# Normalised features handed to TensorE one block at a time, with consecutive blocks in different PSUM banks

**Profile.** The page is one execution under the profiler, slowest core; times in us unless marked ns, Lnnn a source line. Parts: engine busy times, 40 slices in busy tenths (PEclk is TensorE's granted clock), DMA queues, the critical chain, the costliest instruction groups (busy, mean ns, idle before and its releaser), DMA issues.

```text
span 1598.8 us, 23363 instructions
## 1 busy us (share of the span) xinstructions
PE 1433.2 (90%) x9300; PEld 1084.5 (68%) x9300; DVE 850.1 (53%) x1163; ACT 739.6 (46%) x874; POOL 32.3 (2%) x32
## 2 busy tenths in 40 slices
PE   7999888666666677999999999999999999999998
PEld 7989632111121122888889888888888889888887
DVE  4667422121121122866666876666766666876665
ACT  5565333212212213755555664444755555664444
POOL 0033000000000000000000000000000000000000
PEclk9999999989899889999999999999999999999999
DMA  7644999999999999665555356553665555356652
GB/s 237 196 159 163 403 415 427 428 428 427 428 427 428 428 428 370 227 204 190 184 161 182 106 183 196 194 189 117 227 204 189 184 162 181 106 185 197 193 187 79
DMA packets 164101, 400.39 MB, mean 250 GB/s; under 512 B 5768, under 2 KB 136248, under 8 KB 151608
## 3 DMA queue, kind: packets, MB, share of 16 engines
q1 hardware_dynamic: 164008, 399.30, 68.1%
q10 hardware_dynamic: 16, 0.01, 0.0%
HBM read 398.23 MB, written 1.06 MB: 250 GB/s over the span
## 4 chain that ended last, share of the span: by engine, by line
PE 68%; DMA 22%; DVE 4%; ACT 3%; issue 2%; another core or an unknown queue 0%; SPq 0%; DVEq 0%; ACTq 0%
PE ps L1024 20%; PE ps L1028 10%; DMA work<-w_expert_down 6%; DMA work<-w_expert_gate 6%; PE ps L657 6%; PE ps L658 6%; PE ps L659 6%; PE ps L918 3%; DMA ring<-w_expert_up 3%; DMA work<-w_expert_up 3%; DMA ring<-w_expert_down 3%; PE ps L632 3%; PE ps L634 3%; PE ps L633 3%; PE ps L645 1%
## 5 line engine op out<-in xcount | busy, mean ns | idle before, releaser
L2009 DVE TENSOR_TENSOR wl_sb<-raw_sb,wh_sb 128x2048 fp32r<-128x2048 f32 x162 | 371.1, 2292 | 165.0 <-ACT wh_sb L1465 164.9
L1024 PE MATMUL ps<-xT_both,wh_sb 128*128 128x512 f32 x1408 | 352.9, 393 | 5.0 <-DVE xT_both L1672 4.7
L1465 ACT ACTIVATE wh_sb<-raw_sb 128x2048 fp32r<-128x2048 f32 x162 | 309.1, 1909 | 55.9 <-PE ps L634 53.3
L1024 PEld LDWEIGHTS ps<-xT_both,wh_sb 128*128 128x128 f32 x1408 | 255.3, 189 | 54.8 <-DVE xT_both L1672 7.6
L1028 PEld LDWEIGHTS ps<-xT_both,wl_sb 128*128 128x128 f32 x1408 | 191.5, 190 | 13.5
L1028 PE MATMUL ps<-xT_both,wl_sb 128*128 128x256 f32 x1408 | 195.7, 282 | 0.0
L918 PE MATMUL ps<-ring,work 128*32 128x512 f32 x832 | 114.2, 678 | 54.8 <-DMA ring<-w_expert_up 26.5
L657 PE MATMUL ps<-wh_sb,hidh_sb 128*128 128x512 f32 x384 | 150.6, 392 | 0.7 <-DVE wl_sb L2009 0.7
L658 PE MATMUL ps<-wl_sb,hidh_sb 128*128 128x512 f32 x384 | 149.9, 390 | 0.0
L1475 ACT ACTIVATE xT_sb<-ps 128x512 f32<-128x512 f32 x88 | 52.5, 596 | 209.9 <-PE ps L1028 209.9
L659 PE MATMUL ps<-wh_sb,hidl_sb 128*128 128x512 f32 x384 | 149.5, 389 | 0.0
(11 more groups left out here) (320 smaller groups left out, 2009.9 us busy)
## 6 DMA issues: line engine op xcount, KB each, us to landing
raw_sb<-ffn_gate SPq DMA_DIRECT2D x44, 1024.0 KB, 5.3
raw_sb<-ffn_up SPq DMA_DIRECT2D x44, 1024.0 KB, 5.3
raw_sb<-ffn_down SPq DMA_DIRECT2D x44, 1024.0 KB, 4.9
ring<-w_expert_gate SPq DMA_DIRECT2D x20, 2048.0 KB, 48.5
ring<-w_expert_up SPq DMA_DIRECT2D x16, 2048.0 KB, 49.8
ring<-w_expert_down SPq DMA_DIRECT2D x16, 2048.0 KB, 49.6
work<-w_expert_up SPq DMA_DIRECT2D x13, 2048.0 KB, 48.8
work<-w_expert_down SPq DMA_DIRECT2D x13, 2048.0 KB, 49.6
```

What stands on the lines that cost most here:

```text
L1024: pe.matmul(bank(2 * r + n).rearrange("p (m s) -> p m s", m=2), w_h[:, k, n * P:n * P + P], xT_hl[:, :, k, :], start=k == 0, stop=False, s ...
L1465: nc.scalar.activation(wh[j], raw[j], ACT.Copy).then_inc(sem["w_hi"], 1)
L2009: dve.tensor_tensor(wl[j], raw[j], wh[j].bitcast(F32), ALU.subtract).then_inc(raw_free[j], 1)
```

**Starting point.**

| what | value |
|---|---|
| median of 3 runs | 1601.12 us (1600.18 to 1601.91) |
| the profiled execution | 1600.63 us |
| its span | 1598.8 us |
| busy: PE, DVE, ACT | 1433.2 us (90%), 850.1 us (53%), 739.6 us (46%) |
| PE's share of the chain that ended last | 68% (DMA 22%, DVE 4%, ACT 3%) |
| PE's idle time before the first products of an FFN (line 1024), released by line 1672 | 4.7 us in 4 waits |
| PE's idle time before the first products of the mixer (line 632), released by line 1672 | 1.0 us in 2 waits |

**Reference program.**

```python
def rms_norm_2(x, g, eps=RMS_EPS):
    xf = x.astype(jnp.float32)
    y = xf * lax.rsqrt(jnp.mean(xf * xf, axis=-1, keepdims=True) + eps)
    return (y * g.astype(jnp.float32)).astype(x.dtype)

def swiglu(x, w_gate, w_up, w_down):
    return (jax.nn.silu(x @ w_gate) * (x @ w_up)) @ w_down

for l in range(DEPTH_2):                                   # 2
    h = x + 0.5 * swiglu(rms_norm_2(x, ffn1_norm[l]), ffn1_gate[l], ffn1_up[l], ffn1_down[l])   # D_FF 2816
    u = rms_norm_2(h, mix_norm[l])
    z = u @ w_in[l]
    ...
    h = h + jnp.concatenate([y_da, y_sc, y_lru], axis=-1) @ w_out[l]
    x = h + 0.5 * swiglu(rms_norm_2(h, ffn2_norm[l]), ffn2_gate[l], ffn2_up[l], ffn2_down[l])
```

**Patch.** Semaphores count blocks instead of pairs, and blocks are placed so that consecutive ones lie in different banks. At the start and at the mixer entries block k goes to bank k % 4 (`OVER_FOUR`), and the mixer's first two pieces are taken in banks 6 and 7. At the FFN entries (`TWO_FREE`) blocks 0 to 5 are turned first; blocks 6 and 7 are turned into the places of blocks 2 and 3, by PE in the midst of the first gate products, ahead of those of blocks 4 and 5. ACT waits for DVE's low part of blocks 2 and 3 before it reads blocks 4 and 5. The order of `hi` and `lo` on ACT and DVE is left as it was.

```diff
+        TWO_FREE = [(0, 0), (1, 0), (2, 0), (3, 0), (2, 1), (3, 1), (2, 0), (3, 0)]
+        PAIRS, FIRST_SIX = [(0, 1), (2, 3), (4, 5), (6, 7)], [(0,), (1,), (2, 4), (3, 5)]
+        def placed(place, b, k):
+
+            n, half = place[k]
+            return bank(b + n)[:, half * S:half * S + S]
...
             def turn_x(b, t):
-                for k in range(KD):
-                    mm = pe.matmul(bank(b + k // 2)[:, (k % 2) * S + t * P:(k % 2) * S + t * P + P],
-                                   x[:, t, k * P:k * P + P], diag[:, t, :], start=True, stop=True)
-                    if t == TT - 1 and k % 2:
+                for k in (0, 4, 1, 5, 2, 6, 3, 7):
+                    mm = pe.matmul(placed(OVER_FOUR, b, k)[:, t * P:t * P + P], x[:, t, k * P:k * P + P], diag[:, t, :],
+                                   start=True, stop=True)
+                    if t == TT - 1 and k >= 4:
                         mm.then_inc(sem["xnT_ps"], 1)
...
+            def turned(place, t, ks):
+
+                for k in ks:
+                    mm = pe.transpose(placed(place, 0, k)[:, t * P:t * P + P], x[:, t, k * P:k * P + P], ident)
+                return mm
+
+            def turn_raw(n, place, banks):
                 pe.wait_ge(sem["x_act"], 2 * n - 1)
-                turned(0, range(KD))
+                for ks in banks:
+                    turned(place, 0, ks)
                 pe.wait_ge(sem["x_act"], 2 * n)
-                turned(1, range(KD // 2))
-                pe.wait_ge(sem["x_dve"], n)
-                turned(1, range(KD // 2, KD))
+                for ks in banks:
+                    if max(ks) >= KD // 2:
+                        pe.wait_ge(sem["x_dve"], n)
+                    turned(place, 1, ks).then_inc(sem["xnT_ps"], 1)
...
-                        if fresh is not None and f == 0 and k % 2 == 0:
-                            pe.wait_ge(sem["xT_lo"], fresh + k // 2 + 1)
+                        if fresh is not None and f == 0:
+                            pe.wait_ge(sem["xT_lo"], fresh + k + 1)
...
                     if fresh is not None:
-                        for n, k in ((0, 0), (0, 1), (0, 2), (0, 3), (1, 0), (1, 1), (1, 2), (1, 3), (0, 4), (1, 4), (0, 5), (1, 5),
-                                     (0, 6), (1, 6), (0, 7), (1, 7)):
-                            if n == 0 and k % 2 == 0:
-                                pe.wait_ge(sem["xT_lo"], fresh + k // 2 + 1)
-                            long(n, k)
+                        for k in range(KD):
+                            pe.wait_ge(sem["xT_lo"], fresh + k + 1)
+                            if k in (4, 5):
+                                for t in range(TT):
+                                    mm = turned(TWO_FREE, t, [k + 2])
+                                mm.then_inc(sem["xnT_ps"], 1)
+                            long(0, k)
+                            if k == 0:
+                                pe.wait_ge(sem["xT_lo"], fresh + 2)
+                            long(1, k)
...
-                feats(0, 0, XT1 + 14 * L + 4)
-                feats(1, 1)
+                feats(0, 6, XT1 + XT2 * L + KD)
+                feats(1, 7)
                 feats(2, 2)
                 feats(3, 3)
+                feats(4, 0)
                 pe.wait_ge(sem["z2_0"], L + 1)
-                feats(4, 0)
...
+            def norm(n, weight, part, place, xT_hi=xTh, b=0):
+
+                for k in range(KD):
+                    act.wait_ge(sem["xnT_ps"], n + (k % 4 if place is OVER_FOUR else k if k < 4 else k - 2) + 1)
+                    if place is OVER_FOUR and k >= 4:
+                        act.wait_ge(sem["xT_lo"], part + k - 3)
+                    if place is TWO_FREE and k in (4, 5):
+                        act.wait_ge(sem["xT_lo"], part + k - 1)
+                    nc.scalar.activation(xT_hi[:, k, :], placed(place, b, k), ACT.Copy, scale=weight[:, k:k + 1])\
+                        .then_inc(sem["xT_hi"], 1)
...
+            def norm(n, weight, part, place, parts=(xTh, xTl), b=0):
+
+                for k in range(KD):
+                    dve.wait_ge(sem["xT_hi"], part + k + 1)
+                    dve.scalar_tensor_tensor(parts[1][:, k, :], placed(place, b, k), weight[:, k:k + 1], parts[0][:, k, :].bitcast(F32),
+                                             ALU.mult, ALU.subtract).then_inc(sem["xT_lo"], 1)
```

More of the change, by code:

```diff
@@ L441, in two_blocks @@
         W1 = W1_IN + len(O1_ROWS)
-        XT1 = 8
+        XT1, XT2, TURNS1, TURNS2 = KD + 4, 3 * KD + 2, 8, 16
+        OVER_FOUR = [(k % 4, k // 4) for k in range(KD)]
+        TWO_FREE = [(0, 0), (1, 0), (2, 0), (3, 0), (2, 1), (3, 1), (2, 0), (3, 0)]
+        IN_PAIRS = [(k // 2, k % 2) for k in range(KD)]
+        PAIRS, FIRST_SIX = [(0, 1), (2, 3), (4, 5), (6, 7)], [(0,), (1,), (2, 4), (3, 5)]
+        def placed(place, b, k):
+            n, half = place[k]
+            return bank(b + n)[:, half * S:half * S + S]
         NLEV = len(LEVELS)
@@ L641, in tokens3 @@
                     for k in range(KD):
-                        if fresh is not None and t == 0 and k % 2 == 0:
-                            pe.wait_ge(sem["xT_lo"], fresh + k // 2 + 1)
+                        if fresh is not None and t == 0:
+                            pe.wait_ge(sem["xT_lo"], fresh + k + 1)
                         to, ts = bank(b + t)[:, c0:c0 + FS], slice(t * P, t * P + P)
@@ L790, in project1 @@
                 k, last = O1_ROWS[i] // P, i == len(O1_ROWS) - 1
-                pe.wait_ge(sem["xT_lo"], 5 + i)
+                pe.wait_ge(sem["xT_lo"], KD + 1 + i)
                 left, w = (x1h[:, k:k + 2, :], x1l[:, k:k + 2, :]), parts1(W1_IN + i)
@@ L833, in _ @@
             pe.wait_ge(sem["z_hg"], 1)
-            pe.wait_ge(sem["xT_lo"], 6)
+            pe.wait_ge(sem["xT_lo"], KD + 2)
             residual(0)
@@ L844, in _ @@
             project1(3)
-            turn_raw(1)
+            turn_raw(1, IN_PAIRS, PAIRS)
             router_at = ONE["router"][0]
@@ L1083, in _ @@
                 unused(1)
-                turn_raw(3 * L + 2)
-                ffn(L, 0, XT1 + 14 * L, sem["acc_done"])
+                turn_raw(3 * L + 2, TWO_FREE, FIRST_SIX)
+                ffn(L, 0, XT1 + XT2 * L, sem["acc_done"])
                 turn_norm(3 * L + 3)
@@ L1184, in _ @@
                 values2(3)
-                pe.wait_ge(sem["xT_lo"], XT1 + 14 * L + 9)
+                pe.wait_ge(sem["xT_lo"], XT1 + XT2 * L + 2 * KD + 1)
                 project3(13, [0])
@@ L1189, in _, with norm_router @@
                 project3(14, [0]).then_inc(sem["half_done"], 1)
-                pe.wait_ge(sem["xT_lo"], XT1 + 14 * L + 10)
+                pe.wait_ge(sem["xT_lo"], XT1 + XT2 * L + 2 * KD + 2)
                 project3(13, [1]).then_inc(used[buf_mix(13)], 1)
                 project3(14, [1]).then_inc(sem["acc_done"], 1)
-                turn_raw(3 * L + 4)
-                ffn(L, 1, XT1 + 14 * L + 10, sem["stage_done"])
+                turn_raw(3 * L + 4, TWO_FREE, FIRST_SIX)
+                ffn(L, 1, XT1 + XT2 * L + 2 * KD + 2, sem["stage_done"])
         @block.scalar
         def _(act):
-            def norm(n, weight, part=None, xT_hi=xTh, b=0):
-                to = xT if part is None else xT_hi
-                for k in range(4 if part is None else KD):
+            def norm_router():
+                for k in range(4):
                     if k % 2 == 0:
[L1204 to L1210, removed]
+                        act.wait_ge(sem["xnT_ps"], 4 + k // 2 + 1)
+                    nc.scalar.activation(xT[:, k, :], placed(IN_PAIRS, 0, k), ACT.Copy, scale=one_f("norm2")[:, k:k + 1])\
+                        .then_inc(sem["xT_act"], 1)
+            def norm(n, weight, part, place, xT_hi=xTh, b=0):
[7 more added lines that the diff above has]
+                        .then_inc(sem["xT_hi"], 1)
             def squares(t, ns, of):
@@ L1362, in _ @@
             hi1(0)
-            norm(0, one_f("norm1"), 0, x1h, 4)
+            norm(0, one_f("norm1"), 0, OVER_FOUR, x1h, 4)
             hi1(1)
@@ L1429, in _ @@
             keep(1, LEFT, bank(6))
-            norm(1, one_f("norm2"))
+            norm_router()
             squares(1, LEFT, bank(6))
@@ L1508, in _ @@
                 act.wait_ge(sem["prm_ready"], L + 1)
-                norm(3 * L + 2, pf("norm0"), XT1 + 14 * L)
+                norm(TURNS1 + TURNS2 * L, pf("norm0"), XT1 + XT2 * L, TWO_FREE)
                 hi(buf(0, UP), nth(L, 0, UP, 0))
@@ L1531, in _ @@
                 update(3 * L + 3, NE + 3 * L + 2, (sem["acc_done"], 2 * L + 2))
-                norm(3 * L + 3, pf("norm1"), XT1 + 14 * L + 4)
+                norm(TURNS1 + TURNS2 * L + 6, pf("norm1"), XT1 + XT2 * L + KD, OVER_FOUR)
                 hi_mix(2)
@@ L1536, in _ @@
                 act.wait_ge(sem["tb_done"], 1)
-                nc.scalar.activation(scbc.rearrange("p c s -> p (c s)"), bank(0, 2), ACT.Copy).then_inc(sem["z2_0"], 1)
```

(18 more changed lines are left out.)

**Predicted.** PE was taken to set the time behind the experts, through its stalls at four FFN and two mixer entries. +4.0 us at the FFN entries and -0.8 us at the mixer gave +3.2 us: 1604.3 us, range 1600.0 to 1607.0.

**After the run.** About level: a run takes 0.26% more time than it did.

The changed kernel takes 1605.18 us (median of 10 runs, 1603.88 to 1606.54) against 1601.08 us before (10 runs in the same comparison): a ratio of 1.0026, with a 95% interval of 1.0018 to 1.0034. It is slower by 4.1 us. The profiled execution took 1604.19 us, with a span of 1602.4 us, 3.6 us longer than the one before.

The account below looks back on a forecast made before the run.

Parts of the forecast that it names:

- The first product starts sooner: FFN entries: DVE starts after one ACT block instead of two; first product near 1407.9 instead of 1408.85.
- Little of that survives on PE: FFN entries: four transposes move between products and late blocks hold PE; first sixteen products end only 0.3 us sooner.
- ACT comes late to the up weights: FFN entries: ACT's eighth block ends near 1411.7, so the up weights start about 1411.5 instead of following 1409.91.
- The up products start about 1.0 us later at each entry: Four FFN entries: up weights ready near 1415.8, PE free near 1414.5; +4.0 us in all.
- The mixer gains: Two mixer entries: DVE paces the first products and starts one block sooner, about 0.4 us twice; -0.8 us.
- Nothing is given back later: Behind the FFN entries: the following steps have slack and PE bounds them, so none of the loss is recovered.
- The gain at the start is lost: Kernel start: whatever the new handover gains there is hidden behind the experts' loads; no size given.
- The way to the other side: FFN entries: up weights still in time through early late transposes or faster blocks; 1599 us; faster by over 0.2%: 0.14.
- the rival account (PE's broken products): FFN entries, from the experiments: PE's own transposes among products, block waits and late blocks cost the time; no chance given.

**Why the prediction was right, and which terms were mis-sized.**

The prediction was 1604.3 us, slower by 3.2 us; the measurement was 1605.18 us, slower by 4.1 us. The main cause is the one that it named. Every operand here has a high part, made by ACT, and a low part, made by DVE from the high part. At each of the four FFN entries ACT came 1.65 to 2.02 us later to the weights of the second product (the up weights), because two of the eight feature blocks were turned only in the midst of the first products. The slack before those weights were needed was 0.51 to 0.55 us. At the last entry their low part was ready at 1414.20, and the first weight load of the up products before was this line:

```profile
1414.75 1.70 PEld L1024 LDWEIGHTS ps<-xT_both,wh_sb 128*128 128x128 f32 x8
```

So PE stood still for them about 1.0 us at each entry, 3.9 us in all; before, it did not wait for them at all. Counted from the first weight load of the transposes, in us:

| FFN entry | ACT later at the up weights | slack before | up products' first weight load later |
|---|---|---|---|
| first layer, first | 1.69 | 0.51 | 1.17 |
| first layer, second | 1.67 | 0.54 | 1.12 |
| second layer, first | 2.02 | 0.51 | 1.49 |
| second layer, second | 1.65 | 0.55 | 1.10 |

At each entry the lateness less the slack is the loss, within 0.02 us. The sum of the change is then 4.9 us at these entries (put at 4.0 us), about 0.3 us more behind them (put at nothing), and 1.1 us gained at the mixer (put at 0.8 us): 4.1 us instead of 3.2 us.

When PE's long products were made to wait only for the high part of the weights, and its short ones for the low part, the changed kernel fell to 1600.77 us, beside 1601.12 us for the kernel before; the same edit in the kernel before gave 1600.82 us, no change. When only ACT was made late, by 1.4 us of dead copies in the kernel before, that kernel rose to 1604.59 us. So the lateness is enough to make most of the loss, and without the wait most of it goes: the four FFN stages (each from its first transpose to that of the next stage), 5.2 us longer in the changed kernel, were 0.9 us longer with the waits split and 4.3 us longer with ACT made late. Where the 0.9 us lie is taken up below.

Point by point:

- **The first product starts sooner.** Put at about 0.95 us, from handing over one block instead of two. Against the first transpose it came 0.87 us sooner at the last entry (2.27 us instead of 3.14 us), 0.84 and 0.87 us at the two of the first layer, and 0.50 us at the first of the second layer. Right at three of four.
- **Little of that survives on PE.** Put at 0.3 us at the end of the first sixteen products. From the first weight load of the transposes to that of the short products it was 7.25 us before and 7.10 us after at the last entry: 0.15 us. At the first layer's it was 0.08 and 0.12 us, and at the first of the second layer these products ended 0.24 us later than before. The mechanism was right (four transposes moved in between the products, waits at the last two blocks), the size half of what was said or less.
- **ACT comes late to the up weights.** Put at 1.6 us (1411.5 instead of 1409.91 on the old time line). It was 1.65 us at the last entry: the copy started 6.08 us behind the first weight load of the transposes instead of 4.43 us. Right there, in part by luck: eight products of 0.25 us behind a first one at 1407.9 end at 1409.9, and the prediction wrote 1410.4 for the first late block without saying what fills the half microsecond. On its time line that block's transposes ended at 1410.47; a pair of them took 0.38 us, not twice 0.12 us.
- **The up products start about 1.0 us later at each entry.** Counted to the first product itself, as the prediction did, they came 1.04, 1.00, 1.36 and 0.99 us later, 4.4 us in all; counted to their first weight load, 4.9 us. Before, that weight load lay about 0.12 us ahead of the product; after, both begin together, so the slack up to it was 0.55 us, and not the 0.67 us that the prediction read up to the product. This is the term that was mis-sized, 4.0 us instead of 4.4 or 4.9 us by the one count or the other, above all at the first entry of the second layer. The prediction took the last entry's rows for all four. In the second layer's first entry DVE is still at the low part of the gate weights (1115.23 to 1117.51) when ACT's first block is done; DVE's low parts start later behind ACT, and the change has ACT wait for them before its fifth block: 0.83 us of idle time there, against 0.24 us at the last entry. Before, ACT waited for no low part at this place.
- **The mixer gains.** Put at 0.4 us twice. The two mixer stages became 0.5 and 0.6 us shorter, and with the FFN entries put back to pairs these gains alone remained in the trace, at 1600.39 us. The size came out near for other reasons than the one given. DVE started 0.36 us sooner behind ACT, but its eight blocks took 3.39 us instead of 3.22 us. The part that was left out: products wait block by block to the end, so behind DVE's last block one block's three products follow and not two blocks' six, 0.53 us instead of 0.88 us to the second half of the piece. From the first transpose to that second half it was 7.48 us before and 6.94 us after.
- **Nothing is given back later.** The stages say so: the FFN stages are longer by 1.1 to 1.7 us, which is what their entries lost and 0.1 to 0.2 us more at some.
- **The gain at the start is lost.** PE's first products at the start waited 1.0 to 1.5 us for features in the traces with the old start; in those with the new one they waited 1.4 to 2.1 us for features and 0.7 to 0.9 us more for weights. The first FFN starts at 633.9 to 634.9 us in every trace with or without the change. Nothing of a gain is to be seen; an exact size was not tried.

The way to the other side that the prediction named, that ACT and DVE might run the blocks faster in separate banks, did not come: the median block takes 475 ns instead of 490 ns on ACT and 478 ns instead of 476 ns on DVE.

The Trainium skill, page "PSUM — Partial Sum Buffer", section "PSUM bank collisions raise a hardware error", says that two engines must not touch one bank in the same partitions at the same time, and that the hardware reports it and does not stall. That would make the new waits of ACT for DVE the price of handing over single blocks from shared banks. No run here shows a collision, or what one would cost.

What stays open: splitting the waits took the wait off every later gate and up piece too, so how much of the cure was the up piece and how much the gate piece behind it was not separated; in the changed kernel all four waits stood at the up piece. With the waits split, three entries gained 0.06 to 0.14 us up to the first weight load of the up products, and the first of the second layer lost 0.38 us: there PE's own first products end later, which is as much of the rival account (PE's broken products) as the traces bear out. That this comes from DVE's late start there was read from the trace and not tried. Another 0.1 to 0.3 us a stage went behind the entries, and no run shows where.

**What to carry to other kernels.**

A finer handover starts the bottleneck engine sooner, but look at the whole run of the engine that hands over and at what it does next: here eight blocks in one piece became four pieces, and at the last entry the next weights paid 1.65 us for 0.87 us gained. Before making an engine off the critical path later, read the slack of everything that it makes next; 0.51 to 0.55 us was all there was, and what went over it came out in the time, at four places. Where a product reads two parts that are made one after the other, waiting for each part just before its first use can give back such a loss (here 4.3 of the 5.2 us that the FFN stages had lost), and cost nothing measurable in the kernel that had no such wait.

**What was not expected of the hardware.**

The prediction read one entry for all four. The same code at four entries of two layers lost 1.10 to 1.49 us. As far as the traces show, the difference is another piece of DVE's work, 2.28 us long: it lies across the first entry of each layer, and ends 1.86 us behind the first transpose in the first layer (ACT then stood 0.49 us for DVE, and the loss was 1.17 us) but 2.15 us behind it in the second (0.83 us, and 1.49 us). Beyond that the durations came as the rows of before had them: 128x256 blocks at about 0.48 us, weight pieces at 1.90 to 1.97 us on ACT and 2.29 us on DVE, transposes at 0.12 us each in a run (a late pair took 0.38 us), and the granted clock at 0.99 to 1.00 in all of the stages.
